# Order of TensorE's work in a slot of the attention stage: values, scores, then the transposes

## The diff under test

In the five-slot loop of PE, `score` moves ahead of `turn`, and `value_turn` stands between them; `turn` and `turn_back` are now neighbours. No other engine's program changes, nor does any instruction.

```diff
                     if b is not None and b >= 2:
                         values(b - 2)
+                    if b is not None:
+                        score(b)
+                    if k == 0 and att is not None:
+                        value_turn(att)
                     if b is not None and b >= 1:
                         turn(b - 1)
-                    if k == 0 and att is not None:
-                        value_turn(att)
-                    if b is not None:
-                        score(b)
                     if b is not None and b >= 2:
                         turn_back(b - 2)
                     if proj is not None:
```

## What the kernel has to compute

```python
def _attention_mixer(hn, w_in, w_out):
    proj = hn @ w_in
    ...
    for g, (window, dilation) in enumerate(GROUP_PATTERNS):
        q = _rope(qkv[:, :, g, 0], cos, sin)
        k = _rope(qkv[:, :, g, 1], cos, sin)
        v = qkv[:, :, g, 2]
        o, lse = _dilated_window_attention(q, k, v, dilation, window // (2 * dilation))
    ...
# inside the attention, by bands of keys:
    s = jnp.einsum('nhbid,nhbjd->nhbij', q, kw) * (dh ** -0.5)
    s = jnp.where(valid, s, -jnp.inf)
    m = jnp.max(s, axis=-1, keepdims=True)
    p = jnp.exp(s - m)
    o = jnp.einsum('nhbij,nhbjd->nhbid', p, vw) / jnp.sum(p, axis=-1, keepdims=True)
```

## Baseline

| | before |
|---|---|
| median of 3 runs | 2562.94 us (2561.93 to 2566.44) |
| the profiled execution, its own time | 2563.82 us |
| span of its profile | 2561.7 us |
| mean granted clock of PE, share of full speed | 0.938 |
| busy PE / PE weight load | 2274.0 us (89%) / 1906.7 us (74%) |
| busy DVE / ACT / POOL | 1195.7 us (47%) / 896.6 us (35%) / 874.6 us (34%) |
| matmuls of the attention projections (L941), busy | 617.7 + 616.8 + 615.5 us |
| transposes and products of the attention, PE's idle before L903, L911, L921 | 2.8, 1.0, 6.0 us |

### Its profile

The page is one execution under the profiler, slowest core; times in us unless marked ns, Lnnn a source line. Parts: engine busy times, 40 slices in busy tenths (PEclk is TensorE's granted clock), DMA queues, the critical chain, the costliest instruction groups (busy, mean ns, idle before and its releaser), DMA issues. The chain is left out here.

```text
span 2561.7 us, 39013 instructions
## 1 busy us (share of the span) xinstructions
PE 2274.0 (89%) x14360; PEld 1906.7 (74%) x14360; DVE 1195.7 (47%) x2567; ACT 896.6 (35%) x2226; POOL 874.6 (34%) x1303
## 2 busy tenths in 40 slices
PE   4999999999999999999999689796999950758788
PEld 3788888888888888888888468675888740647677
DVE  5344444444444444343334266534227999335433
ACT  4234443344434344344334333323343210232222
POOL 0766555666676665511111012200111100312200
PEclk6999999999999999999999689898999985879989
DMA  4222223233222223322222189555555510963433
GB/s 140 62 67 79 85 79 93 89 101 88 79 85 79 87 79 105 93 77 66 65 69 58 37 289 309 208 175 192 170 147 152 155 44 6 260 186 138 146 135 123
DMA packets 176358, 300.87 MB, mean 117 GB/s; under 512 B 35504, under 2 KB 110256, under 8 KB 172720
## 3 DMA queue, kind: packets, MB, share of 16 engines
q1 hardware_dynamic: 176176, 298.43, 37.7%
HBM read 180.23 MB, written 86.67 MB: 104 GB/s over the span
## 5 line engine op out<-in xcount | busy, mean ns | idle before, releaser
L941 PE MATMUL att_pj<-hT_hi,att_wh 128*128 128x512 f32 (+1 forms) x1728 | 617.7, 357 | 7.8 <-DVE att_wl L772 7.8
L941 PE MATMUL att_pj<-hT_hi,att_wl 128*128 128x512 f32 (+1 forms) x1728 | 616.8, 357 | 0.0
L941 PE MATMUL att_pj<-hT_lo,att_wh 128*128 128x512 f32 (+1 forms) x1728 | 615.5, 356 | 0.0
L672 POOL TENSOR_TENSOR att_sw<-att_sw,att_rope 128x1280 f32<-128x1280 f32 x48 | 189.1, 3940 | 555.8 <-DMA att_sw<-att_t 554.0
L941 PEld LDWEIGHTS att_pj<-hT_hi,att_wh 128*128 128x128 f32 x1728 | 327.4, 189 | 53.3 <-DVE att_wl L772 8.2
L941 PEld LDWEIGHTS att_pj<-hT_lo,att_wh 128*128 128x128 f32 x1728 | 327.5, 190 | 45.3
L941 PEld LDWEIGHTS att_pj<-hT_hi,att_wl 128*128 128x128 f32 x1728 | 327.2, 189 | 44.2
L807 DVE TENSOR_TENSOR att_t<-att_t,att_rope 128x1280 f32<-128x1280 f32 x48 | 72.2, 1504 | 359.1 <-DMA att_sw<-att_t 359.1
L690 ACT ACTIVATE att_pr<-att_pr,att_stats 128x256 f32<-128x256 f32 (+2 forms) x480 | 216.2, 454 | 46.4 <-DVE att_stats L783 46.4
L714 ACT COPY att_t<-att_pj 128x512 f32<-128x512 f32 (+1 forms) x216 | 110.0, 509 | 262.4 <-PE att_pj L941 260.9
L796 DVE COPY att_pt<-att_tr 128x512 f32<-128x512 f32 (+1 forms) x224 | 119.2, 568 | 132.8 <-PE att_tr L888 132.6
(11 more groups left out here) (243 smaller groups left out, 4454.0 us busy)
## 6 DMA issues: line engine op xcount, KB each, us to landing
att_raw<-in_w_att_dram SPq DMA_DIRECT2D x72, 512.0 KB, 3.5
att_sw<-att_t SPq DMA_DIRECT2D x192, 160.0 KB, 2.8
comb_o<-o_scratch SPq DMA_DIRECT2D x60, 256.0 KB, 4.3
o_scratch<-att_o SPq DMA_DIRECT2D x72, 128.0 KB, 1.8
placed_f<-att_place SPq DMA_DIRECT2D x8, 1024.0 KB, 4.5
e_scratch<-att_place SPq DMA_DIRECT2D x8, 1024.0 KB, 4.4
comb_fpre<-placed_f SPq DMA_DIRECT2D x16, 512.0 KB, 5.6
f_scratch<-comb_ft SPq DMA_DIRECT2D x16, 512.0 KB, 3.9
```

Source lines behind the costliest of these rows:

```text
L672: pool.tensor_tensor(sw[:], sw[:], rope[:, 1], ALU.mult).then_inc(sin_done, 1)
L941: last = pe.matmul(pj[:, c % 3, 0:n], w[:, (3 * unit + which) % 2, kt], h[:, kt, lo:lo + n], start=(r == 0), stop=(r == CHUNK_MMS - 1))
```

## A guess before measuring

The prediction took PE to set the time in the attention stage. It summed 2563 + 34 + 4 - 11 to about 2589 us, rounded the gain up to forecast 2588 us, and gave a range of 2560 to 2603 us.

## On the chip

Run time went up by 1.8%.

| | before | after |
|---|---|---|
| median | 2561.62 us (6 runs, 2556.56 to 2566.44) | 2607.0 us (6 runs, 2604.99 to 2614.12) |
| ratio, 95% interval | | 1.0182 (1.0164 to 1.0200) |
| span of the profiled execution | 2561.7 us | 2602.9 us |
| start of the next stage's first projection in it | 1475.29 us | 1516.85 us |

The change made the kernel 1.8% slower. In the two profiled executions the next stage starts 41.6 us later and the spans differ by 41.2 us, so the time was lost in the attention stage.

A forecast was written before the change was run, and what follows sets the result against it.

The forecast's parts named there:

- The loss of the first slots: First slot of each round: PE stands for the queries' low part, 1.5 us over 23 rounds, 34 us, plus 4 us.
- The gain of one change of form a slot: 115 slots with projections: transposes standing together remove one change of PE's form, 0.10 us a slot, about 11 us returned.
- The strongest way to the other side: Attention stage: low part ready a microsecond or more earlier in most other rounds, about 2551 us; faster by over 0.2%: 0.13.

## Review

### Why the prediction was wrong in size

The prediction was slower, 2588 us, because PE would stand, idle, in the first of the five slots of each round; the kernel took 2607.0 us, slower for that reason, but above the upper bound of 2603 us. The main cause of the loss is shown: in the first slot of each round PE reaches the scores before VectorE has made the low part of the rotated queries, which before was made while PE ran the transposes. The list of PE's waits has 50.6 us before the scores, in all 23 rounds, where before it had none. With the first slots alone put back to the old order the kernel took 2546.5 us, and in the changed order, with the first block of each unit computed from the high parts alone so that it need not wait for the low part, 2546.2 us, against 2560.3 us before.

- **The loss of the first slots, put at 34 + 4 = 38 us (1.5 us in each of 23 rounds and 0.5 us more in eight), is the term that was mis-sized; it measured 58.6 us.** The step counted the work behind the stand, scores and transposes, at its old duration, and named no lower clock. In 11 of the 22 rounds behind the first, PE was granted the lower clock after it had stood (0.50 of full speed, 1.2 GHz), and in one of these the ten transposes of the values took 2.19 us instead of 1.18. A kernel in the changed order, in which PE ran 12 to 16 useless transposes during the stand, had the scores no sooner, but full clock in all 22 rounds, and took 2593.3 us: so the lower clock is worth about 14 us of the outcome. In the profiled executions its first slots were 16.0 us shorter than in the changed kernel. Of the clock's levels, the Trainium skill, "TensorE: Matmul & The Clock Gate", section "Part 1: The HAM clock gate", says that the gate passes either half or all of the pulses; the trace agrees, with 0.50 and 1.00.
- **The same term assumed that the low part would end where it did before.** It ended 0.57 us later in its slot on average (in one round 3.16 us behind the last projection's start instead of 2.58). In the slot ahead, too, the transposes now come after the scores, so evacuation, masks and exponentials shift by 0.90, 0.82 and 0.64 us, and the casts and the rotation that lead to the low part follow them in the same queues. With the new order in the first slots alone, the low part ended where it did before, and PE's wait for it was 13.5 us shorter in all.
- **That the waiting at full clock came out near the 38 us was luck.** With useless transposes in the stand, and so at full clock, the first slots lost 42.6 us. But with the new order in the first slots alone, which is the waiting that the prediction described, they lost 37.5 us, of which 8.7 us were the lower clock: 28.8 us of waiting. The prediction had that too high, and the later end of the low part, which it left out, added some 14 us. It had read one round, in which the low part was ready 0.33 us before the scores. In the eight rounds that it priced at 2.0 us each the margin was 0.56 to 0.70 us, and those of them at full clock lost 1.3 to 1.5 us; of the others, priced at 1.5 us, those at full clock lost 1.0 to 1.3 us.
- **The gain of one change of form a slot (between the 64-row scores and the 128*128 transposes), put at 0.10 us and 11 us, was right in kind and somewhat small.** A slot other than the first became 0.15 us shorter, 13.6 us in 92 slots: eight transposes followed by transposes take 0.93 us, followed by scores 1.02 us, and the transposes of the result 0.14 us behind transposes instead of 0.19 us behind scores. The Trainium skill, "TensorEngine Tiling (Array Packing)", section "Key Properties", says that a change of tiling mode drains TensorE; the slots, 0.15 us shorter with one change less, agree.
- **The last round was left out.** It has no projections to work on, and went from 49.5 to 44.2 us. The order changed there, but the clock also fell later in it (15.7 us after the last projection instead of 7.9), so what the order alone is worth there stays open.
- **The strongest way to the other side**, that the low part is ready in most rounds and some 2551 us come out, did not occur in the changed kernel: the scores waited in all 23 rounds. Its price was near that of the kernel in which the wait is gone (2546 us).

The prediction's sum, 2563 + 34 + 4 - 11, gives 2590 and not 2589 us; nothing turns on it. By terms, and for the profiled executions: 42.6 us of waiting at full clock, 16.0 us by the lower clock, 2.2 us in the projections, less 13.6 and 5.3 us, make 41.9 us; the next stage started 41.6 us later. What decides in which rounds the clock falls stays open: it fell behind stands of 1.59 us and did not behind others of 1.59 and 2.53 us.

### What to carry to other kernels

Before moving an instruction forward on the engine that sets the time, look up when its last operand is ready and what it was that hid the making of it; a list of waits in which the operand has no row says only that there was some margin, here 0.22 to 0.70 us behind the first round. Look at more than one round, for the margin is what a new stand is reckoned from. Price a new stand of PE with the lower clock behind it as well as by its length. An order can be good in most slots and bad in one kind: with the old order kept only in the first slot of each round, this change was a gain of 0.55% (2546.5 us against 2560.3).

### What the runs showed of the hardware

In the changed kernel a stand of PE of 1.6 to 2.5 us in an otherwise busy stage was followed by the lower clock in 11 of 22 rounds, and then cost up to 2.8 us more than the stand itself (5.92 us from the scores to the projections instead of 3.13). With the new order in the first slots alone the stands were 1.1 to 1.6 us, and the lower clock followed in 6 of 22 rounds, behind a stand of 1.31 us at the shortest. With useless transposes in the stand, leaving 0.7 us of idle time or less, this happened in no round of 22, and with the wait for the low part taken away, behind stands of up to 0.85 us, in none either.
